# A streaming-encoder trunk on eight cores: at most four weight blocks in flight from block 162 on

## The edit

Before SyncE issues block b, from block 162 on, it waits until block b - 4 has landed whole (all 16 parts of its transfer, or of its pair's). The wait stands ahead of the one for the buffer.

```diff
+IN_FLIGHT, IN_FLIGHT_FROM = 4, FFN[1]
...
+            def wait_ahead_landed(b):
+
+                if b >= IN_FLIGHT_FROM:
+                    ahead = b - IN_FLIGHT - (b - IN_FLIGHT in SECONDS)
+                    sp.wait_ge(raw_loaded[PLACE[ahead]], 16 * LOADS[ahead])
+
             def load_two(b):
 
+                wait_ahead_landed(b)
                 wait_left_by_mixer(b)
                 wait_left_by_mixer(b + 1)
...
             def load(b):
+                wait_ahead_landed(b)
                 wait_left_by_mixer(b)
```

## What the kernel has to compute

```python
def swiglu(x, w_gu, w_down):
    g, u = jnp.split(x @ w_gu, 2, axis=-1)
    return (jax.nn.silu(g) * u) @ w_down
...
    for layer in range(DEPTH):
        h = h + 0.5 * swiglu(rmsnorm(h, ffn_norm[layer, 0]), ffn_w_gu[layer, 0], ffn_w_down[layer, 0])
        hn = rmsnorm(h, mix_norm[layer])
        if layer < N_A_LAYERS:
            a = layer
            h = h + rg_lru_block(hn, lru_w_in[a], lru_conv_w[a], lru_conv_b[a], lru_gate_w[a],
                                 lru_gate_b[a], lru_a_param[a], lru_w_out[a])
        else:
            b = layer - N_A_LAYERS
            h = h + swa_sink_attention(hn, k_band, v_band, valid, attn_w_q[b], attn_sinks[b],
                                       attn_w_o[b], pos)
        h = h + 0.5 * swiglu(rmsnorm(h, ffn_norm[layer, 1]), ffn_w_gu[layer, 1], ffn_w_down[layer, 1])
        if layer == N_A_LAYERS - 1:
            k_band, v_band, valid = shared_kv(h, kv_norm, w_kv, pos)
    return rmsnorm(h, final_norm)
```

## Baseline

| | |
|---|---|
| Median of 3 runs | 764.88 us |
| Lowest | 762.92 us |
| The profiled execution | 765.55 us, its span 763.8 us |
| Spans of the eight cores | 758.8 to 763.8 us |
| TensorE matmul busy | 744.7 us, 98% of the span |
| DMA read | 164.96 MB, 216 GB/s over the span |

### One profiled run, no edit

How to read it: one execution, slowest core, us unless ns; L and a number is a source line. 1 busy time by engine, 2 the same in 40 slices (tenths; PEclk the granted TensorE clock), 3 DMA queues, 4 the chain that set the end, 5 groups by cost and what they waited for, 6 DMA issues and landing times.

```text
span 763.8 us, 8143 instructions; the slowest of 8 cores (758.8 to 763.8 us)
## 1 busy us (share of the span) xinstructions
PE 744.7 (98%) x3206; PEld 509.0 (67%) x3206; DVE 317.2 (42%) x430; ACT 257.0 (34%) x346; POOL 175.4 (23%) x84
## 2 busy tenths in 40 slices
PE   8999999999999999999999999899999999999976
PEld 7888788888888888888887445677643343643422
DVE  5675213344211433434668967888212121421101
ACT  5643223232212232334432993777200000320001
POOL 0154454435443544443422000000001000000000
PEclk9999999999999999999999999999999999999998
DMA  8994433232323230001495999999999999999993
GB/s 255 321 328 152 136 113 107 84 111 84 109 89 105 88 106 28 1 1 56 133 336 202 299 324 299 331 343 341 328 340 340 333 333 343 338 330 339 338 340 99
DMA packets 35797, 165.76 MB, mean 217 GB/s; under 512 B 4912, under 2 KB 5296, under 8 KB 25392
## 3 DMA queue, kind: packets, MB, share of 16 engines
q1 hardware_dynamic: 34800, 164.77, 65.4%
q10 hardware_dynamic: 960, 0.47, 0.3%
HBM read 164.96 MB, written 0.26 MB: 216 GB/s over the span
## 4 chain that ended last, share of the span: by engine, by line
PE 89%; DMA 6%; DVE 3%; ACT 1%; issue 1%; SPq 0%; DVEq 0%; ACTq 0%
PE bank L1486 17%; PE bank L1488 16%; PE bank L1487 16%; PE bank L1571 9%; PE bank L1596 9%; PE bank L1583 5%; DMA raw_act<-weights_dram 5%; PE bank L1610 4%; PE bank L1646 4%; PE bank L1614 2%; DVE rounded_view L1239 1%; PE bank L1684 1%; PE bank L1526 1%; PE bank L1530 1%; PE bank L1534 1%; PE bank L1686 1%
## 5 line engine op out<-in xcount | busy, mean ns | idle before, releaser
L1486 PE MATMUL bank<-hg_hi,w_hi 128*128 128x512 f32 x384 | 149.9, 390 | 0.0
L1488 PE MATMUL bank<-hg_hi,w_lo 128*128 128x512 f32 x384 | 149.4, 389 | 0.0
L1487 PE MATMUL bank<-hg_lo,w_hi 128*128 128x512 f32 x384 | 149.4, 389 | 0.0
L524 POOL TENSOR_TENSOR w_lo<-raw_early,w_hi 128x1024 fp32r<-128x1024 f32 x30 | 74.3, 2478 | 133.3 <-ACT w_hi L682 133.3
L524 POOL TENSOR_TENSOR w_lo<-raw_first,w_hi 128x1024 fp32r<-128x1024 f32 (+1 forms) x30 | 69.8, 2327 | 85.8 <-ACT w_hi L682 85.8
L1487 PEld LDWEIGHTS bank<-hg_lo,w_hi 128*128 128x128 f32 x384 | 72.1, 188 | 15.3 <-issue 0.2
L1486 PEld LDWEIGHTS bank<-hg_hi,w_hi 128*128 128x128 f32 x384 | 72.1, 188 | 15.1 <-issue 0.2
L1488 PEld LDWEIGHTS bank<-hg_hi,w_lo 128*128 128x128 f32 x384 | 72.1, 188 | 15.0
L1037 DVE TENSOR_TENSOR tmp<-bank,norms 128x512 f32<-128x512 f32 x44 | 30.0, 690 | 108.0 <-PE bank L1488 108.0
L1486 PE MATMUL bank<-act_hi,w_hi 128*128 128x512 f32 x176 | 68.6, 390 | 0.4 <-DVE act_lo L1106 0.4
L652 POOL TENSOR_TENSOR rs<-mean_sq,minus_half 128x1 f32<-128x1 f32 x6 | 4.7, 787 | 279.0 <-DVE mean_sq L1315 279.0
(11 more groups left out here) (260 smaller groups left out, 1032.4 us busy)
## 6 DMA issues: line engine op xcount, KB each, us to landing
raw_early<-weights_dram SPq DMA_DIRECT2D x63, 512.0 KB, 11.4
raw_hg<-weights_dram SPq DMA_DIRECT2D x20, 1024.0 KB, 15.1
raw_act<-weights_dram SPq DMA_DIRECT2D x20, 1024.0 KB, 13.9
raw_ring<-weights_dram SPq DMA_DIRECT2D x15, 1024.0 KB, 13.1
raw_first<-weights_dram SPq DMA_DIRECT2D x22, 512.0 KB, 3.5
raw_early<-weights_dram SPq DMA_DIRECT2D x10, 1024.0 KB, 14.6
raw_more<-weights_dram SPq DMA_DIRECT2D x17, 512.0 KB, 8.0
h<-weights_dram SPq DMA_DIRECT2D x8, 1024.0 KB, 15.1
```

What stands on the lines that cost most here:

```text
L524: unit.tensor_tensor(lo[:, cols], raw(b)[:, cols], hi[:, cols].bitcast(F32), ALU.subtract).then_inc(done, 1)
L1486: nc.tensor.matmul(dst, hi, x_hi[:, k, :], start=(k == 0), stop=False)
L1487: nc.tensor.matmul(dst, hi, x_lo[:, k, :], start=False, stop=False)
L1488: mm = nc.tensor.matmul(dst, lo, x_hi[:, k, :], start=False, stop=(k == k_tiles - 1))
```

## On the chip

New time over old: 1.031, so slower.

The changed kernel takes 788.06 us (786.74 to 790.68, 4 runs), against 764.88 us before. The ratio, compared on one chip, is 1.031 (95% interval 1.0275 to 1.0342): slower by some 24 us. All times, medians and ratios from here on are of undisturbed runs only, each ratio against runs of the kernel before on the same chip.

The account below looks back on a forecast made before the run. The prediction took the weight stream to bound the kernel: 764.9 us plus about 1.5 us (0.02 us for each of some 90 transfers) gives about 766.5 us, with 8 chances in 10 for 761.5 to 780 us.

Parts of the forecast that it names:

- What bounds the kernel: From 540 to 740 us the weight stream at 333 to 342 GB/s sets the end; any loss moves it one for one.
- No bytes, no reordering, no price for the waits: From block 162 on the change only shortens the queue: no bytes removed, order kept, nothing else added.
- At most four blocks: In the weight stream after the change, at most four blocks (2 MB) are in flight.
- The fixed part of about 2.0 us: A lone 512 KB weight transfer lands after 3.6 us; less 1.55 us for its bytes, about 2.0 us is fixed.
- The margin: At each next issue, 1 MB left (3.1 us) covers the fixed part with about 1 us spare; loss about 1.5 us.
- The way in which it could be clearly slower: Eight cores loading lengthen the fixed part to 3.5 us: stream 6% slower, end at 781 us; slower by over 2%: 0.16.
- The chances: For the whole kernel: faster by over 2% 0.04, within 2% 0.80, slower by over 2% 0.16.

## Review

### Why the prediction was wrong

The main cause: with the change the weight stream, which sets the end of this kernel, runs at 309 GB/s in place of 336 from block 162 on, because too little is left in the queue when SyncE, having waited for a landing, issues the next transfer. For the 78.6 MB of those blocks that is 20 us. Letting six blocks be in flight in place of four, with every wait still there, took the kernel back to 764.9 us (0.9985 of the kernel before), and eight blocks to 765.1 us. About half of the lower rate is time in which engines hold no packet (they are busy for 95.5% of the time in place of 99.4%), the other half packets that take longer (3.10 us of the engines' time per MB in place of 2.97).

**What bounds the kernel: right.** The forecast took the weight stream as the bound from 540 us on and said that any loss in it moves the end one for one. The last weights of the chain landed at 770.3 us in place of 750.5, and the slowest profiled core ended 21.1 us later. One reading beside it was off: the second largest of TensorE's waits before the change was not for weights (1.9 us) but for VectorE, 2.6 us in six waits:

```profile
PE bank L1610 <- DVE rounded_view L1239: 2.6, 6, 1.2
```

After the change that wait is 2.7 us, so nothing hangs on it.

**No bytes, no reordering, no price for the waits: right.** The two kernels in which the same waits let six or eight blocks be in flight show it, and a wait costs SyncE 0.02 us between a landing and the next issue. "At most four blocks" is not exact: where a pair follows a single block, five can be in flight, at 19 of the 94 transfers from block 162 on, by the order in the kernel.

**The fixed part of about 2.0 us: roughly right for a transfer alone.** With two blocks allowed in flight, a 1 MB pair alone in its queue landed after 4.8 us. At the forecast's 3.1 us for 1 MB that leaves 1.7 us of fixed part, at the 425 GB/s that this pair reached 2.3 us. Of the 30 transfers whose median of 3.6 us the forecast took for 512 KB, eight were of 384 KB; the 22 of 512 KB have a median of 3.5 us, which changes little.

**The margin: wrong, and this was the step that failed.** The forecast said that the 1 MB left at a landing lasts 3.1 us and so covers the 2.0 us with 1 us to spare, and allowed 0.02 us of loss per transfer, 1.5 us in all. It took the average rate of a full queue, 337 GB/s, as the speed at which the left-over is used up. The kernel in which only two blocks may be in flight, so that a pair is alone in its queue, shows other numbers, both for what is left and for what it has to cover: once running, the engines move 425 GB/s, so that 1.05 MB last 2.5 us; a landing is reported at the end of a stretch of 1.13 us in which they taper off, a time in which engines that are done with an earlier pair can already use up a later one; and the next pair needs 0.77 us until anything moves and 1.40 us more at only 170 GB/s. As an estimate from these figures, the 2.5 us, of which up to 1.1 are gone at the landing, do not cover 2.2 us. This is worked out from a pair alone; that it is the course at every landing of the changed kernel is not shown. In the changed kernel the rate swings accordingly, between 178 and 246 GB/s around a landing at 682.1 us and 437 GB/s 2.5 us later. The loss is 24 us in all over the 94 transfers that wait, 0.25 us each. That is small per transfer, but 16 times the 1.5 us that were allowed.

The Trainium skill, "DMA: Bandwidth & Descriptors", section "Anatomy of one DMA — SWDGE (gpsimd) path", fits the time of a transfer issued by GpSimd as 2.0 us and its bytes over 436 GB/s; an estimate by it for 1.05 MB is 4.4 us, and the trace, for such a pair alone, issued by SyncE, has 4.8 us. The same section puts most of the fixed part behind the last byte, in the confirmation that the write has landed. Here at most 1.13 us lie at the end and 2.2 us at the start are idle or slow, so this trace puts more of it ahead of the full rate.

**The way in which it could be clearly slower: near in size, and by luck.** It supposed a fixed part of 3.5 us for every transfer under load, 6% of the stream and 781 us. The rate fell by 8% and the kernel took 788 us. But with only two blocks allowed in flight pairs landed after 4.8 us and the kernel took 896.6 us, where a long fixed part for every transfer would have given about 1020 us: 3.9 us, which is what is left of the 7.0 us that pairs took in the changed kernel when 3.1 us go to their bytes. The chip is less loaded in that run (215 GB/s on the profiled core from 640 to 680 us), so a longer fixed part at full load is not excluded by it alone. But in a kernel without pairs, with four 512 KB transfers in flight and a fixed part of 3.9 us, 2 MB would arrive every 1.55 + 3.9 = 5.5 us, 381 GB/s, above what the stream needs, and nothing would be lost; that kernel took 779.48 us, 10.4 us (1.35%) more than the same kernel without the waits. So a long fixed part cannot be the whole cause.

**The chances were too sure.** The forecast gave 16% to what came, over a margin of 1 us that rested on a lone 512 KB transfer and an average rate. Four blocks in flight stand just below the knee: 1 or 1.5 MB left at the next issue (pairs among single blocks) cost 24 us, 1.5 MB (no pairs) 10.4 us, 2 MB or more (six blocks allowed) nothing.

What stays open is how the shortfall divides between engines that end at different moments, the slow first 1.40 us of a transfer, and the load of the other cores. Engines without a packet cannot be all of it: in the kernel without pairs, with four blocks in flight, they were busy for 98.6% of the time in place of 99.3%, and the rate still was 311 to 325 GB/s in place of 330. No run took one of the three away.

### What to carry to other kernels

When a transfer waits for an earlier one to land, reckon with what is left in the queue at that landing and not only with the total in flight. The estimate above suggests dividing it by the rate of a burst (425 GB/s here), not by the shared average, and comparing it with the whole time until the next transfer runs at full rate. In this kernel two of its largest transfers (2 MB) behind the one that is waited for were enough, and one (1 MB) was not; to let only the free buffers pace the stream took the same time. Read the loss in GB/s rather than in the DMA share: the rate of the changed kernel was down from 500 us on, some 200 us before TensorE lost time, with a share between 0.93 and 0.99, and single transfers lost 1.5 to 6% of the rate at a share of 0.99 to 1.01.

### What the runs showed of the hardware

- One core's engines moved 425 GB/s for 1.60 us of a lone 1 MB transfer, but 333 to 342 GB/s for hundreds of microseconds with the queue full and all eight cores loading. So a full queue does not run the engines at the highest rate that they reach.
- A transfer that starts with nothing ahead of it has 1.40 us in which the engines count as busy (0.85) and move 170 GB/s. The DMA share alone hides that: after the change it was 0.96 from 620 to 660 us, while the rate had gone from 340 to 313 GB/s.
- Letting eight blocks (4 MB) be in flight in place of a far deeper queue, in which transfers took 32.5 to 36.4 us to land, changed nothing: ratio 1.0006.
- Single transfers of 512 KB in place of the 1 MB pairs cost 0.5% of the kernel with a deep queue (769.06 us, ratio 1.0048; 330 against about 337 GB/s).
